# Two hybrid layers behind an expert block: earlier turns, a later group root, a rounded decay spread, squares added on the vector engine

**Profiler page.** How to read it: one execution, slowest core, us unless ns; L and a number is a source line. 1 busy time by engine, 2 the same in 40 slices (tenths; PEclk the granted TensorE clock), 3 DMA queues, 4 the chain that set the end, 5 groups by cost and what they waited for, 6 DMA issues and landing times.

```text
span 2418.6 us, 37270 instructions
## 1 busy us (share of the span) xinstructions
PE 2301.9 (95%) x16002; PEld 2137.0 (88%) x16002; DVE 1600.6 (66%) x2015; ACT 1182.6 (49%) x1403; POOL 0.2 (0%) x4
## 2 busy tenths in 40 slices
PE   6999899999899899999998999899899999998997
PEld 6787788888799789999898999799789999998997
DVE  7987799999695457445546664686466445655763
ACT  1534477777453443434854444453443435744442
POOL 0000000000000000000000000000000000000000
PEclk8999899999999999999999999899999999999999
DMA  7454399999444234444333454354243444243552
GB/s 294 152 182 145 145 371 373 371 369 375 157 180 163 88 122 147 150 143 154 105 122 140 157 175 157 122 175 169 93 140 140 157 154 143 105 151 128 192 180 82
DMA packets 62324, 427.44 MB, mean 177 GB/s; under 512 B 7632, under 2 KB 9936, under 8 KB 11728
## 3 DMA queue, kind: packets, MB, share of 16 engines
q1 hardware_dynamic: 62160, 425.06, 48.5%
HBM read 423.99 MB, written 1.05 MB: 176 GB/s over the span
## 4 chain that ended last, share of the span: by engine, by line
PE 85%; DVE 9%; ACT 3%; issue 2%; DMA 0%; SPq 0%; ACTq 0%; DVEq 0%
PE banks L1770 59%; PE banks L1788 9%; PE quad L1788 5%; DVE area_y L2241 2%; ACT area_y_rounded L658 1%; PE single L1504 1%; PE quad L453 1%; PE single L360 1%; DVE slot_rounded L987 1%; PE quad L355 1%; PE single L571 1%; PE quad L519 1%; PE quad L558 1%; PE quad L432 1%; PE quad L546 1%
## 5 line engine op out<-in xcount | busy, mean ns | idle before, releaser
L1770 PE MATMUL banks<-spare_rounded,slot_rounded 128*128 128x272 f32 (+1 forms) x2176 | 627.8, 289 | 0.0
L1770 PE MATMUL banks<-spare_rounded,area_y_rounded 128*128 128x272 f32 (+1 forms) x1504 | 440.8, 293 | 12.7 <-DVE hn_rounded L976 12.7
L1770 PE MATMUL banks<-area_x_rounded,slot_rounded 128*128 128x272 f32 (+1 forms) x1568 | 447.2, 285 | 0.0
L1770 PE MATMUL banks<-hn_rounded,area_y_rounded 128*128 128x272 f32 (+1 forms) x1504 | 433.7, 288 | 0.0
L1770 PEld LDWEIGHTS banks<-spare_rounded,slot_rounded 128*128 128x128 f32 x2176 | 416.4, 191 | 0.0
L987 DVE TENSOR_TENSOR slot_rounded<-slot,area_y_rounded 128x2048 fp32r<-128x2048 f32 x118 | 269.8, 2290 | 216.7 <-ACT area_y_rounded L658 216.3
L1770 PEld LDWEIGHTS banks<-spare_rounded,area_y_rounded 128*128 128x128 f32 x1504 | 288.0, 192 | 20.2 <-DVE hn_rounded L976 13.6
L1770 PEld LDWEIGHTS banks<-area_x_rounded,slot_rounded 128*128 128x128 f32 x1568 | 296.9, 189 | 0.0
L1770 PEld LDWEIGHTS banks<-hn_rounded,area_y_rounded 128*128 128x128 f32 x1504 | 287.5, 191 | 0.1
L658 ACT ACTIVATE area_y_rounded<-slot 128x2048 fp32r<-128x2048 f32 x118 | 223.9, 1906 | 55.3 <-PE banks L1770 55.3
L987 DVE TENSOR_TENSOR slot_rounded<-slot,area_x_rounded 128x2048 fp32r<-128x2048 f32 x52 | 119.2, 2292 | 112.6 <-ACT area_x_rounded L658 112.4
(11 more groups left out here) (534 smaller groups left out, 5308.8 us busy)
## 6 DMA issues: line engine op xcount, KB each, us to landing
slot<-in_units_second SPq DMA_DIRECT2D x236, 1024.0 KB, 4.8
slot<-in_units_moe SPq DMA_DIRECT2D x100, 1024.0 KB, 5.0
slot<-in_units_first SPq DMA_DIRECT2D x32, 1024.0 KB, 5.0
spare<-in_units_moe SPq DMA_DIRECT2D x20, 1024.0 KB, 5.1
spare<-in_units_first SPq DMA_DIRECT2D x6, 1024.0 KB, 5.0
slot<-in_units_second SPq DMA_DIRECT2D x8, 768.0 KB, 4.2
slot<-in_units_first SPq DMA_DIRECT2D x2, 576.0 KB, 3.6
h<-in_x SPq DMA_DIRECT2D x1, 1024.0 KB, 8.4
```

What stands on the lines that cost most here:

```text
L1770: ins = nc.tensor.matmul(out, weights[w], x[a], start=start and i == 0, stop=stop and i == 2, **kw)
```

**Starting point.**

- median of three runs: 2421.28 us
- the profiled execution: 2420.36 us, span 2418.6 us
- TensorE matmul busy: 2301.9 us, 95%
- VectorE busy: 1600.6 us, 66%
- ScalarE busy: 1182.6 us, 49%
- granted TensorE clock, mean: 0.974

**Task.**

```python
def hybrid_layer(h_res, valid, ...):
    h = rmsnorm(h_res, n_mix_pre)
    proj = jnp.einsum('bld,de->ble', h, w_in)
    ...
    y_a = short_conv_mixer(a_b, a_c, a_x, conv_a, valid)
    y_b = ssd_mixer(s_z, s_xbc, s_dt, ...)
    y_c = retention_mixer(r_q, r_k, r_v, r_g, valid)
    y_d = stick_breaking_mixer(sb_q, sb_k, sb_v, valid)
    ...
    mix = jnp.einsum('bld,de->ble', merged, w_out)
    h_res = h_res + rmsnorm(mix, n_mix_post)
    f = jnp.einsum('bld,df->blf', rmsnorm(h_res, n_ffn_pre), w_ffn_in)
    f_gate, f_up = jnp.split(f, 2, axis=-1)
    f = jnp.einsum('blf,fd->bld', jax.nn.silu(f_gate) * f_up, w_ffn_out)
    return h_res + rmsnorm(f, n_ffn_post)

# in ssd_mixer (16 heads in 4 groups):
    xdt = xs * dt[..., None]
    acs = cumsum(a)                                   # decay, one row per head
    seg = jnp.exp(where(causal, acs[l] - acs[s], -inf))
    y_diag = einsum('bcgjls,bcsgjp->bclgjp', cb * seg, xdt)
    ...
    yg = yg * lax.rsqrt(jnp.mean(yg * yg, axis=-1, keepdims=True) + EPS)   # per group
# in retention_mixer (4 heads of 256):
    y = (y - mu) * lax.rsqrt(var + EPS)
```

**Modification.** Six edits in the two layers:

- The three turns of the inner values stand behind the convolution groups 12, 15 and 18 and no longer 13, 18 and 22; the vector engine scales them behind steps 4, 5 and 6 of the short convolution and no longer 4, 6 and 7.
- The reciprocal of the group root and the eight scalings by it stand behind the rotation of the keys, no longer ahead of it.
- The decay row of a head is spread to 128 partitions by one product of rounded operands: the rows are kept as a rounded part and the rest (`acs_parts`), and a `pick` matrix adds both. Two vector operations per layer make the parts.
- For the group totals the vector engine first adds the two tiles of each group, and the tensor engine takes four products with ones and no longer eight.
- For the width totals of the output and the down projection the vector engine adds tiles 0 to 6, and the tensor engine takes two products with ones at the end and no longer eight between groups.
- In the first block three small copies set up `acs_parts` and `pick`, and two semaphores become one.

```diff
+    def group_totals(nth):
+        pe.wait_ge(s.added.sem, s.added.at(L, nth))
+        for g in range(4):
+            ins = nc.tensor.matmul(m.quad[:, 512 * g + q0:512 * g + T], m.ones[:, :], w.th[:, 2 * g, :], start=True, stop=True)
+        tick(ins, s.stat)
...
-    def width_square(nth, t):
-        pe.wait_ge(s.width_squared.sem, s.width_squared.at(L, nth * KT + t + 1))
-        ins = add_squares(t, Q)
-        if t == KT - 1:
-            tick(ins, s.stat)
+    def width_total(nth):
+        pe.wait_ge(s.added.sem, s.added.at(L, nth + 3))
+        nc.tensor.matmul(m.single[:, Q], m.ones[:, :], m.th[:, 0, Q], start=True, stop=False)
+        pe.wait_ge(s.width_squared.sem, s.width_squared.at(L, (nth + 1) * KT))
+        tick(nc.tensor.matmul(m.single[:, Q], m.ones[:, :], m.th[:, KT - 1, Q], start=False, stop=True), s.stat)
...
-    turned_behind = {plan.conv[13]: 0, plan.conv[18]: 1, plan.conv[22]: 2}
+    turned_behind = {plan.conv[12]: 0, plan.conv[15]: 1, plan.conv[18]: 2}
...
-        tick(nc.tensor.matmul(m.quad[:, 512 * (h % 2) + q0:512 * (h % 2) + T], m.ident[0:16, h:h + 1].to_broadcast([16, 128]),
-                              m.acs[:, Q], start=True, stop=True), s.spread)
+        tick(nc.tensor.matmul(m.quad[:, 512 * (h % 2) + q0:512 * (h % 2) + T], m.pick[:, h:h + 1].to_broadcast([48, 128]),
+                              m.acs_parts[:, Q], start=True, stop=True), s.spread)
...
     for g in plan.ret_q:
         group(g)
-    pe.wait_ge(s.squared.sem, s.squared.at(L, 1))
-    for g in range(SSD_GROUPS):
-        ins = total([w.th[:, 2 * g + i, :] for i in range(2)], m.quad[:, 512 * g + q0:512 * g + T])
-    tick(ins, s.stat)
+    group_totals(1)
...
+    tick(nc.vector.tensor_copy(m.acs_parts[0:16, :], m.acs[:, :]), s.dve_step)
+    settle()
+    tick(tt(m.acs_parts[32:48, :], m.acs[:, :], m.acs_parts[0:16, :].bitcast(F32), ALU.subtract), s.decay_sum)
...
-        if t in (4, 6, 7):
-            scale_inner((4, 6, 7).index(t))
+        if t in (4, 5, 6):
+            scale_inner(t - 4)
...
+    def add_pairs(nth):
+        v.wait_ge(s.squared.sem, s.squared.at(L, nth))
+        x = w.th.rearrange("p (g i) t -> p g i t", i=2)
+        tick(tt(x[:, :, 0, :], x[:, :, 0, :], x[:, :, 1, :], ALU.add), s.added)
...
     for h in range(RET_HEADS):
         rotate(plan.ret_q[2 * h], plan.ret_q[2 * h + 1], w.rq, 2 * h)
         seen(plan.ret_q[2 * h], plan.ret_q[2 * h + 1])
-
-    v.wait_ge(s.std.sem, s.std.at(L, 2))
-    tick(nc.vector.reciprocal(w.ssd_root[:, :, :], w.ssd_root[:, :, :]), s.dve_step)
-    settle()
-    for t in range(KT):
-        tick(stt(w.yb[:, t, :], w.yb[:, t, :], par("ssd_norm", t), w.ssd_root[:, t // 2, :], ALU.mult, ALU.mult), s.y_ready if t == KT - 1 else s.dve_step)
+        if h == 1:
+            add_pairs(1)
+
     for h in range(RET_HEADS):
         rotate(plan.ret_k[2 * h], plan.ret_k[2 * h + 1], m.rk, 2 * h)
         seen(plan.ret_k[2 * h], plan.ret_k[2 * h + 1])
+    v.wait_ge(s.std.sem, s.std.at(L, 2))
+    tick(nc.vector.reciprocal(w.ssd_root[:, :, :], w.ssd_root[:, :, :]), s.dve_step)
+    settle()
+    for t in range(KT):
+        tick(stt(w.yb[:, t, :], w.yb[:, t, :], par("ssd_norm", t), w.ssd_root[:, t // 2, :], ALU.mult, ALU.mult), s.y_ready if t == KT - 1 else s.dve_step)
...
-    seen(*plan.sb_k)
+    seen(*plan.sb_k[:4])
+    add_pairs(2)
+    seen(*plan.sb_k[4:])
...
+    def add_widths(nth, tiles):
+        for t in tiles:
+            v.wait_ge(s.width_squared.sem, s.width_squared.at(L, nth * KT + t + 1))
+            tick(tt(w.th[:, 0, :], w.th[:, 0, :], w.th[:, t, :], ALU.add), s.added if t == KT - 2 else s.dve_step)
+            settle()
...
+    add_widths(0, range(1, 5))
     low(0)
+    add_widths(0, range(5, KT - 1))
     low(1)
     root_of(4, m.root[:, Q])
...
+    add_widths(1, range(1, KT - 1))
     root_of(6, m.root[:, Q])
```

More of the change, by code:

```diff
@@ L220, in second_signals @@
     s.squared = signal("squared", 2)
+    s.added = signal("added", 4)
     s.stream_squared = signal("stream_squared", KT)
@@ L531, in second_tensor @@
         group(g)
[L532 to L535, removed]
+    group_totals(2)
     values(plan.sb_v, KT // 2, 3)
@@ L596, in second_tensor @@
             group(g, (w.merged_high, w.merged_low))
[L597 to L600, removed]
+    width_total(0)
     ff = [g for four in plan.ff for g in four]
@@ L610, in second_tensor @@
                 group(g, (w.ff_high, w.ff_low))
[L611 to L615, removed]
+    width_total(1)
 def second_scalar(act, nc, m, s, plan, L):
@@ L1038, in second_vector @@
     settle()
-    tick(nc.vector.tensor_tensor_scan(m.acs[:, :], m.ones_row[:, 0:T], m.dt_arg[:, :], 0.0, ALU.mult, ALU.add), s.decay_sum)
+    tick(nc.vector.tensor_tensor_scan(m.acs[:, :], m.ones_row[:, 0:T], m.dt_arg[:, :], 0.0, ALU.mult, ALU.add), s.dve_step)
+    settle()
+    tick(nc.vector.tensor_copy(m.acs_parts[0:16, :], m.acs[:, :]), s.dve_step)
+    settle()
+    tick(tt(m.acs_parts[32:48, :], m.acs[:, :], m.acs_parts[0:16, :].bitcast(F32), ALU.subtract), s.decay_sum)
     def scale_inner(b):
@@ L1135, in second_vector @@
         seen(plan.ret_q[2 * h], plan.ret_q[2 * h + 1])
+        if h == 1:
+            add_pairs(1)
+    for h in range(RET_HEADS):
+        rotate(plan.ret_k[2 * h], plan.ret_k[2 * h + 1], m.rk, 2 * h)
+        seen(plan.ret_k[2 * h], plan.ret_k[2 * h + 1])
     v.wait_ge(s.std.sem, s.std.at(L, 2))
@@ L1141, in second_vector @@
         tick(stt(w.yb[:, t, :], w.yb[:, t, :], par("ssd_norm", t), w.ssd_root[:, t // 2, :], ALU.mult, ALU.mult), s.y_ready if t == KT - 1 else s.dve_step)
-    for h in range(RET_HEADS):
-        rotate(plan.ret_k[2 * h], plan.ret_k[2 * h + 1], m.rk, 2 * h)
-        seen(plan.ret_k[2 * h], plan.ret_k[2 * h + 1])
     seen(*plan.ret_v)
@@ L1310, in second_vector @@
     settle()
-ACT_STEPS, DVE_STEPS = 73, 202
+ACT_STEPS, DVE_STEPS = 73, 214
 def second_sync(sp, nc, m, s, plan, L, weights):
@@ L2042, in first_scalar @@
     tick(f(m.latent_roots[:, 0:2], m.latent_sums[:, 0:2], ACT.Sqrt, bias=m.eps[:, 0:1], scale=1.0 / Q_RANK), s.act1_step)
-    tick(f(m.latent_roots[:, 2:4], m.latent_sums[:, 2:4], ACT.Sqrt, bias=m.eps[:, 0:1], scale=1.0 / KV_RANK), s.latent_std)
+    tick(f(m.latent_roots[:, 2:4], m.latent_sums[:, 2:4], ACT.Sqrt, bias=m.eps[:, 0:1], scale=1.0 / KV_RANK), s.norm_std)
     for i in (3, 4):
@@ L2207, in first_vector @@
     v.wait_ge(m.loaded_early.sem, 16 * 2)
+    tick(copy(m.acs_parts, m.zeros[0:48, 0:T]), s.dve1_step)
+    tick(copy(m.pick, m.ident[0:48, 0:16]), s.dve1_step)
+    settle()
+    tick(copy(m.pick[32:48, :], m.ident[32:48, 32:48]), s.dve1_step)
     for b in range(2):
@@ L2299, in roots @@
     def roots(which):
-        v.wait_ge(s.norm_std.sem, which + 1)
+        v.wait_ge(s.norm_std.sem, which + 2)
         link(nc.vector.reciprocal(m.norm_roots[:, which, :], m.norm_roots[:, which, :]))
@@ L2335, in first_vector @@
     weights_low(5)
-    v.wait_ge(s.latent_std.sem, 1)
+    v.wait_ge(s.norm_std.sem, 1)
     settle()
@@ L2565, in first_signals @@
     s.latents_ready = Signal(sem("first_latents_ready"))
-    s.latent_std = Signal(sem("first_latent_std"))
     s.latent_root = Signal(sem("first_latent_root"))
@@ L2679, in program @@
         m.dt, m.acs, m.ea = sb("dt", [16, T]), sb("acs", [16, T]), sb("ea", [16, 1])
+        sb("acs_parts", [128, T])
+        sb("pick", [128, 16])
+        m.acs_parts, m.pick = rounded("acs_parts", T)[0:48, :], rounded("pick", 16)[0:48, :]
         m.acs_col, m.dt_col = sb("acs_col", [128, 3, 16]), sb("dt_col", [128, 3, 16])
```

**Predicted.** The tensor engine, busy 95% of the span, was taken to set the time: 2421.3 - 32.7 for work and waits removed + 9.2 net for the turns = 2397.8, called 2399 us for some returning vector engine waits; range 2388 to 2412.

**Effect.** The kernel needs nearly the same time, 0.44% less.

The changed kernel takes 2410.04 us (median of six, 2406.68 to 2412.42), the kernel before 2421.28 us: ratio 0.9956, 95% interval 0.9943 to 0.9969, about 11 us less. The gain is beyond the noise, but it is less than half a percent: the time is just inside the range, and the gain is only half of the 22 us forecast. The profiled execution took 2406.68 us, its span is 2404.9 us, and its mean granted clock fell from 0.974 to 0.971.

The account below looks back on a forecast made before the run.

Parts of the forecast that it names:

- the turns at a net cost of 9.2 us: Inner-value turns in both layers: 20.8 us of new waits, less old waits of 4.4 and about 7.2 us; net +9.2 us.
- the other edits at a gain of 32.7: Tensor engine, both layers: group totals 7.1, width totals 9.9, decay spreads 9.6, key-rotation waits 6.1 us; sum -32.7 us.
- where the turns would wait, and how long: Second and third turns in each layer wait for the vector engine's scaling, about 5.2 us each, 20.8 us in all.
- the term of the pauses: New tensor engine waits at the second and third turns: 10.4 us per layer, 20.8 us in all.
- slower alternative: Each of four pauses drops the tensor clock, about 5 us each, and spreads are scalar/vector bound: about 2427 us; slower 0.03.
- what was given back behind the turns: At the crossed products, about 7.2 of the 7.4 us of old waiting goes, set against the new turn waits.
- the rounded spread: The 32 decay spreads each become one rounded product, 0.30 us less each: 9.6 us gained.
- this bound by the scalar and vector engines: Decay spreads turn out bound by the scalar and vector chain; part of the slower case, about 2427 us.
- the totals: Both layers: group totals lose four products each, 7.1 us; width totals lose six each, one hidden, 9.9 us.
- the group root behind the key rotation: Tensor engine waits for key rotations held back by the reciprocal go whole: 6.1 us gained.

**Why the prediction was half right.**

The forecast was 2399 us, 22 us less than before; the measured gain is 11 us. The main cause of the small gain is the three turns of the inner values moved forward (products that put the keys on the partitions; the second and the third wait until the vector engine has scaled the block before). They cost about 21 us: alone in the kernel before they took it from 2422.1 to 2441.8 us, and with them put back the changed kernel took 2387.7 us where it takes 2410.0. All other edits together bring 31 us by the ratio to the kernel before. The forecast had the turns at a net cost of 9.2 us and the other edits at a gain of 32.7; the step that failed is the first of these sums. It put the fall of the clock behind the pauses at nothing, where it cost 8 us, and counted too much of the old waiting as given back.

**Right: where the turns would wait, and how long.** The forecast read from the trace of before that the scaling that frees the bank stands behind a low part of a weight unit, and this behind a high part that the scalar engine makes only after the copy of the group at which the next turn would stand. It gave four waits of 5.2 us; the trace after has 20.9 us in four waits, the longest 5.2. With the scaling put ahead of the low parts, and nothing else changed, the waits at the turns were gone and the kernel took 2378.2 us. The page "Perfetto Trace Analysis" of the Trainium skill ("Optimization Strategy") advises just this way of reading: find the gap, find what releases it, and make that start sooner; here the vector engine had ended the step ahead of the scaling at 774.1 us and began the scaling only at 781.0.

**Wrong: the term of the pauses was sized by the idle time alone.** The forecast named a fall of the tensor clock behind each pause, but only as its slower alternative, and left it out of the sum. It did come, each time. From the start of the resumed turn to the end of the third group behind it the changed kernel took 12.3 and 12.0 us in layer one, against 10.1 and 10.0 us with the scaling put first; in layer two 11.9 and 11.8 against 9.9 and 9.9. That is 2.0 us each, about 8 us in all. The granted clock was 0.68 over the ten microseconds around the first pause, and 1.00 there in every variant without it: 1.2 GHz when the engine resumed after it had stood still for 5.2 us. The Trainium skill ("TensorE: Matmul & The Clock Gate", "What's actually happening") has the low clock as the default state that activity releases; the trace agrees, since each pause of 5.2 us was followed by slow products, and the wait of 2.2 us in layer one of the kernel with the late turns was not. The price in the slower alternative, 5 us a pause, was two and a half times what was measured.

**Wrong in part: what was given back behind the turns.** The forecast let 7.2 of the 7.4 us of waiting at the crossed products go (the products that follow the last turn, half of them in the banks that it leaves). They went, but the spread of the first decay row then waited 6.5 us for the masked products, which stand behind the same two low parts on the vector engine. With the turns alone moved in the kernel before, it was 9.3 and 9.4 us from the first crossed product to the first gate group in the two layers, where the kernel before had 11.6 and 10.4: 3.2 us gained. (The changed kernel has 8.3 and 8.4 us there, but two of the shorter spreads stand in that stretch too.) The first gate groups run at half clock behind the new wait, as they did before in layer one, but in layer two mostly not: from the first gate group to the second it was 6.9 and 6.8 us with the turns alone and 6.8 and 5.6 us before, 1.2 us more in all. So the terms of the turns come to 20.9 + 8 + 1.2 - 4.4 - 3.2 = 22.5 us, where the two experiments measured 20 to 22 by their medians.

**Wrong in size: the rounded spread.** The forecast took 0.30 us off each of 32 spreads, 9.6 us. The spread alone in the kernel before gained 5.8 us. The product is as much shorter as was thought (0.65 us before, 0.32 after, from its start to the next product's), but the product with the weighted decay behind it then stands ready before its data are: its waits grew from 3.9 to 8.1 us, 4.2 of the 9.6 us. The forecast had named this bound by the scalar and vector engines, but left it out of the sum. In many heads the weighting stands behind a low part of 2.3 us on the vector engine, whose high part stands ahead of the clip on the scalar engine.

**Right: the totals.** The group totals in retention took 3.67 us with eight products; four take half, and the stretch with the second totals became 1.8 us shorter in layer one and 1.7 us in layer two, as forecast. The width totals gained 2.4 and 2.0 us in the output projection, where 2.3 and 2.1 were forecast from six products removed, one of them hidden, and 2.9 and 2.6 us in the down projection, where 2.8 and 2.6 were forecast. (The forecast's own terms, eleven products a layer at 0.46 and 0.43 us, give 9.8 us and not 9.9.) The added sums cost nothing that the trace shows: the vector engine's busy time rose from 1600.6 to 1617.3 us, in idle time.

**Right, and too small: the group root behind the key rotation.** The forecast took the 6.1 us of waiting off. From the end of the retention query groups to the start of the fifth value group it was 45.3 us before and 38.7 after in layer one, 45.9 and 38.5 in layer two, 14.0 us in all; the halved totals account for 3.6 of them, so this edit brought about 10. Neither it nor the totals were run alone; their shares are read from these stretches of the two traces. The wait went, and with it a fall of the clock to 0.75 over six microseconds, seen only where the root stands ahead of the rotation (0.72 over 948 to 954 us with the turns alone moved). That the sum of all the gains came out near the forecast, 31 us for 32.7, is in part luck: the spread brought some 4 us less and the group root some 4 us more.

**What to carry to other kernels.**

When work that waits for another engine is moved forward, look at what stands ahead of its partner in that engine's list, and move the partner too: the same scaling, put ahead of a weight split that nobody needed yet, turned a loss of 21 us into a gain of 9.5. Count a new pause of the tensor engine of some five microseconds with what its clock costs behind it (here 2.0 us on top of 5.2). When a product on a busy engine is made shorter, check how much slack the chain that feeds the next product has; here it was used up after some half of the saving.

**What was not expected of the hardware.**

- A pause of 5.2 us cost 7.2 us. In layer one the work resumed at 781.7 us and the clock, 0.68 over 776 to 786 us, was at 1.00 over 787 to 794. A pause of 2.2 us left the clock at 1.00.
- The same wait was not always followed by the same clock. Behind the wait of 3.7 us at the crossed products of layer one the granted clock was 0.50 over 815 to 819 us in the kernel before and 1.00 over 815 to 819 us in the changed kernel with the turns put back, where the wait ended 1.2 us later.
- A rounded product over 48 partitions and 272 columns between other products took 0.3 us from its start to the next product's start (871.14 to 871.46 in the changed kernel), not the 0.125 us of one in a row of them; the full-precision one took 0.65 us (836.54 to 837.19 in the kernel before). The difference, 0.3 us, is what the forecast used.
- Profiled executions of programs that are the same in their first 640 us entered layer one up to 4.7 us apart (649.4 and 654.1 us), which is more than half of what the spread was worth. A difference of that size can be read from the stretch that the edit touches, or from the ratio to runs on the same chip.
